# One ring of five banks for the scores and the first pass of prompt attention

### Which function is being tuned?

```python
def fox_attend(q, c_q, q_pos, k, v, c_k):
    s = jnp.einsum('bqhd,bkhd->bhqk', q, k).astype(jnp.float32) * (HEAD_DIM ** -0.5)
    s = s + jnp.swapaxes(c_q, 1, 2)[..., :, None] - jnp.swapaxes(c_k, 1, 2)[..., None, :]
    causal = jnp.arange(k.shape[1])[None, :] <= q_pos[:, None]
    s = jnp.where(causal, s, -jnp.inf)
    p = jax.nn.softmax(s, axis=-1)
    return jnp.einsum('bhqk,bkhd->bqhd', p.astype(v.dtype), v)
```

### Which lines change?

The five banks 0 to 4 are handed out in one ring, in the order in which TensorE uses them within a head. `score_bank` and the new `first_bank` hold the bank of each use. `holders` follows who used the bank before; a second table serves the scores of the last head, which has no first passes of a next head. In the part ahead of the first head, where first passes stand alone, a use waits for the earlier first pass on its bank. Nothing else is changed.

```diff
-    score_bank = [XB - SB + i if st_ not in first else XB - SB + (KG * st_ + i) % SB for st_ in range(NST) for i in range(KG)]
+    NXB = SB + NPRE
+    score_bank, first_bank = {}, {}
     uses = []
     for st_ in range(NST):
         ahead_, n0_, n1_ = first.get(st_, (0, 0, 0))
         cut_ = cuts(n0_, n1_)
         for i in range(KG):
-            uses.append(("score", 0, KG * st_ + i, score_bank[KG * st_ + i]))
-            uses += [("first", ahead_, m_, XB + m_ % NPRE) for m_ in range(cut_[i], cut_[i + 1])]
+            score_bank[KG * st_ + i] = len(uses) % NXB
+            uses.append(("score", 0, KG * st_ + i, len(uses) % NXB))
+            for m_ in range(cut_[i], cut_[i + 1]):
+                first_bank[m_] = len(uses) % NXB
+                uses.append(("first", ahead_, m_, len(uses) % NXB))
...
-                    dve.tensor_reduce(pm[:, b % 2, r, ch:ch + 1], c.bank[XB + n % NPRE][:, 0:w], AX.X, ALU.max
+                    dve.tensor_reduce(pm[:, b % 2, r, ch:ch + 1], c.bank[first_bank[n]][:, 0:w], AX.X, ALU.max
...
-                was, dh, m = held[kind, n]
+                was, dh, m = (held_last if h == NF - 1 and kind == "score" else held)[kind, n]
...
-                    bank_free(h, "first", n)
+                    if alone:
+                        pe.wait_ge(pre_max, at(NPR, 1, max([m + 1 for m in range(n) if first_bank[m] == first_bank[n]], default=0)))
+                    else:
+                        bank_free(h, "first", n)
                     q = slice(r * P, (r + 1) * P)
-                    bank = c.bank[XB + n % NPRE]
+                    bank = c.bank[first_bank[n]]
```

More of the change, by code:

```diff
@@ L954, in fox_prompt, with holders @@
         for i in range(KG):
-            uses.append(("score", 0, KG * st_ + i, score_bank[KG * st_ + i]))
-            uses += [("first", ahead_, m_, XB + m_ % NPRE) for m_ in range(cut_[i], cut_[i + 1])]
[L958 to L965, removed]
+            score_bank[KG * st_ + i] = len(uses) % NXB
[3 more added lines that the diff above has]
+                uses.append(("first", ahead_, m_, len(uses) % NXB))
+    def holders(is_last):
+        held_, latest = {}, {}
+        for turn_ in (-1, 0):
+            for kind_, ahead_, m_, bank_ in uses:
+                if turn_ == 0:
+                    if is_last and ahead_:
+                        continue
+                    k_, at_head, m2 = latest[bank_]
+                    held_[kind_, m_] = (k_, at_head - ahead_, m2)
+                latest[bank_] = (kind_, turn_ + ahead_, m_)
+        return held_
+    held, held_last = holders(False), holders(True)
     ROWS_MID = {4: 3, 8: 4, 13: 5, 19: 6, 26: 7}
@@ L1413, in bank_free, with first_pass @@
                     pe.wait_ge(pre_max, at(NPR, h + dh + 1, m + 1))
-            def first_pass(h, n0, n1):
+            def first_pass(h, n0, n1, alone=False):
                 for n in range(n0, n1):
@@ L1540, in _ @@
             pe.wait_ge(qone_set, 2)
-            first_pass(0, 0, pre_end[0])
+            first_pass(0, 0, pre_end[0], True)
             turn_first(1)
             turn_first(2)
-            first_pass(0, pre_end[0], pre_end[0] + 4)
+            first_pass(0, pre_end[0], pre_end[0] + 4, True)
             maxima_to_rows(0, 0)
-            first_pass(0, pre_end[0] + 4, pre_end[1])
+            first_pass(0, pre_end[0] + 4, pre_end[1], True)
             turn_first(3)
-            first_pass(0, pre_end[1], pre_end[1] + 4)
+            first_pass(0, pre_end[1], pre_end[1] + 4, True)
             pe.wait_ge(mrow_done, 1)
@@ L1551, in _ @@
             for g in range(4, NG):
-                first_pass(0, pre_end[1] + 2 * g - 4, pre_end[1] + 2 * g - 2)
+                first_pass(0, pre_end[1] + 2 * g - 4, pre_end[1] + 2 * g - 2, True)
                 turn_first(g)
```

### Where does the old version spend its time?

How to read it: one execution, slowest core, us unless ns; L and a number is a source line. 1 busy time by engine, 2 the same in 40 slices (tenths; PEclk the granted TensorE clock), 3 DMA queues, 4 the chain that set the end, 5 groups by cost and what they waited for, 6 DMA issues and landing times. The chain is left out here.

```text
span 3406.4 us, 43038 instructions
## 1 busy us (share of the span) xinstructions
PE 3137.2 (92%) x14908; PEld 2121.3 (62%) x14908; DVE 2003.0 (59%) x3301; ACT 988.5 (29%) x1969; POOL 695.6 (20%) x1307
## 2 busy tenths in 40 slices
PE   7999999999996999999999999999676896599998
PEld 6888888888775545454554454544343553388886
DVE  6434434434366887877778778786377564534443
ACT  1111111111112445444454444544233111122221
POOL 3474875875780000000000000000000000000000
PEclk9999999999997999999999999999877787699999
DMA  6545545545476202001020010100211786344541
GB/s 197 174 144 193 181 151 190 188 145 190 135 233 173 50 15 47 21 24 40 19 47 22 21 43 19 31 18 4 71 62 56 202 224 200 95 131 125 151 136 60
DMA packets 363217, 359.88 MB, mean 106 GB/s; under 512 B 178052, under 2 KB 305772, under 8 KB 363012
## 3 DMA queue, kind: packets, MB, share of 16 engines
q1 hardware_dynamic: 296226, 264.36, 27.0%
q10 hardware_dynamic: 61872, 74.09, 6.4%
q0 software_dynamic: 4928, 18.96, 1.4%
HBM read 257.61 MB, written 99.61 MB: 105 GB/s over the span
## 5 line engine op out<-in xcount | busy, mean ns | idle before, releaser
L1332 ACT ACTIVATE p<-bank,ncol 128x512 f32<-128x512 f32 (+1 forms) x864 | 532.7, 653 | 691.7 <-PE bank L1495 467.7
L1186 DVE TENSOR_REDUCE pm<-bank 128x1 f32<-128x512 f32 (+2 forms) x864 | 525.4, 640 | 198.3 <-PE bank L1425 155.4
L783 PE MATMUL bank<-xhi,whi 128*128 128x512 f32 x1024 | 412.2, 403 | 15.9 <-DVE wlo L614 14.8
L783 PE MATMUL bank<-xhi,wlo 128*128 128x512 f32 x1024 | 405.8, 396 | 0.0
L783 PE MATMUL bank<-xlo,whi 128*128 128x512 f32 x1024 | 404.8, 395 | 0.0
L1445 PE MATMUL bank<-p,v_tok 128*64 128x512 f32 (+2 forms) x1728 | 402.6, 572 | 0.9 <-ACT o_parts L1313 0.5
L1494 PE MATMUL bank<-qhi,kst 128*128 128x512 f32 (+1 forms) x864 | 375.3, 434 | 6.7 <-ACT p L1332 5.4
L1425 PE MATMUL bank<-kone,qone 66*128 66x512 f32 (+2 forms) x864 | 338.7, 409 | 19.5 <-DVE pm L1186 15.3
L1495 PE MATMUL bank<-qlo,kone 65*128 65x512 f32 (+1 forms) x864 | 328.5, 380 | 0.0
L1494 PEld LDWEIGHTS bank<-qhi,kst 128*128 128x128 f32 x864 | 163.3, 189 | 209.8 <-issue 128.2
L612 DVE CAST whi<-wraw 128x3072 fp32r<-128x3072 f32 (+2 forms) x64 | 106.6, 1665 | 293.9 <-PE bank L783 275.5
(11 more groups left out here) (396 smaller groups left out, 4840.2 us busy)
## 6 DMA issues: line engine op xcount, KB each, us to landing
wraw<-in_w_in SPq DMA_DIRECT2D x40, 1536.0 KB, 7.2
x_tok<-in_x_prompt SPq DMA_DIRECT2D x32, 512.0 KB, 5.5
wraw<-in_w_in SPq DMA_DIRECT2D x16, 1024.0 KB, 5.8
gate_t<-fstage ACTq DMA_DIRECT2D x64, 256.0 KB, 2.8
mx_x<-in_x_prompt SPq DMA_DIRECT2D x32, 512.0 KB, 3.7
out_y_prompt<-mx_xo ACTq DMA_DIRECT2D x32, 512.0 KB, 4.1
wraw<-in_w_in SPq DMA_DIRECT2D x8, 1560.0 KB, 8.3
ssm_consts<-st_part POOLq DMA_DIRECT2D x12, 1024.0 KB, 5.4
```

Of the source, the lines that this page charges most:

```text
L783: mm = pe.matmul(dst, lhsT, rhs, start=(k == 0 and ws is whi and xs is xhi), stop=(k == KD - 1 and ws is wlo))
L1186: dve.tensor_reduce(pm[:, b % 2, r, ch:ch + 1], c.bank[XB + n % NPRE][:, 0:w], AX.X, ALU.max).then_inc(pre_max, 1)
L1332: act.activation(p[:, n % PS, q0:512], c.bank[score_bank[n]][:, q0:512], ACT.Exp, bias=ncol[:, KG * r + i:KG * r + i + 1]).then_inc(ex, 1)
```

### How long did it take before?

| | |
|---|---|
| time, median of 3 runs | 3421.38 us (3412.9 to 3421.91) |
| profiled execution: its own time, span | 3408.44 us, 3406.4 us |
| TensorE matmul busy | 3137.2 us (92%) |
| VectorE busy | 2003.0 us (59%) |
| ScalarE busy | 988.5 us (29%) |
| exponentials, L1332, 864 | 532.7 us busy, 653 ns each |
| maxima, L1186, 864 | 525.4 us busy, 640 ns each |
| scores, L1494 and L1495, 864 each | 375.3 and 328.5 us busy |
| first pass, L1425, 864 | 338.7 us busy, 409 ns each |

### What did the forecast say?

TensorE was taken to set the pace in the prompt-attention stage, 206.33 us busy in 210. About 30 us gained less 12 lost gave net about 18, of which 15 were kept: 3406 us, between 3384 and 3430.

### What happened to the run time?

Run time went down by 0.68%.

| | before | after |
|---|---|---|
| time, median of 5 runs | 3418.92 us (3411.22 to 3421.91) | 3394.64 us (3390.82 to 3397.42) |
| profiled execution: its own time, span | 3408.44, 3406.4 us | 3392.45, 3390.3 us |
| attention loop, first score to the start of its last step, profiled | 1286.9 us | 1271.3 us |

The ratio is 0.9932, with a 95% interval of 0.9916 to 0.9949: 24 us less by the medians, 16 us by the two profiled executions, of which the loop over the heads holds 15.6.

What follows compares the result with a forecast made beforehand.

Steps and rivals of the forecast that it cites:

- Plain steps: Some 17 of 36 steps in each of six heads: scores' waits for exponentials all but vanish, 0.3 us each, about 30 us.
- Steps with four first passes: VectorE late after a query split or normalization: fourth score behind the late maximum; five a head at 0.4 us, 12 us lost.
- With five first passes: Steps where VectorE is late after a query split or normalization: last waits for same maximum as before, end does not move.
- The other side: VectorE, at 78%, becomes the limit; scores inherit first-pass waits in most steps, 0.2 us over 186 steps, ending near 3440 us.

Runs made afterwards that it cites:

- second comparison: The ring as changed, nothing edited, measured again on another chip beside the kernel before: 3391.2 us beside 3411.45, ratio 0.9943.

### Why was the prediction right?

It forecast 3406 us, 15 us less; measured were 24 us less (3418.92 to 3394.64 us), and 20 less in a second comparison (3411.45 to 3391.2). The direction and the main cause were right. Of the terms of the sum one was mis-sized, one came out right by other steps than it named, and one was missed; that they nearly make up for each other is luck.

Scores are read by ScalarE's exponential, first passes by VectorE's maximum; before, scores alternated between two banks and first passes between three. The main cause is that a score, above all the third of a step, no longer waits for the exponential of the score two before: of the 162 such waits counted before, 145 were the third score's, and in a plain step the matmuls behind one came 0.18 us earlier in the ring. With that one wait put back into the ring, the kernel took 3431.12 us, 20 us more than before the change on the same chip and 36 to 40 more than the ring, and 18 of the 19 steps that the ring had made shorter lost their gain. The wait put back cost 0.02 to 0.08 us a step more than the old one. With a wait at the same place that never holds the kernel took 3394.0. So neither the waiting instruction nor the shorter holes of the first passes (18.9 us in the ring for 49.4 before, and 18.8 with the old wait put back) carry the gain. Nor does a third bank for the scores, taken from the first pass: with three and two banks the kernel took 3478.83 us, since first passes stood 122.6 us for maxima in place of 49.4. The Trainium skill, page "Perfetto Trace Analysis", section "Optimizing Tensor Performance", Matmuls, advises to rotate independent matmul groups through different PSUM banks so that their evacuation overlaps; the trace agrees with 0.18 us in a plain step, and adds that the same five banks in another split cost 68 us.

Point by point:

- *Plain steps, in which VectorE is not late, gain 0.3 us, 17 a head, 30 us in all.* Right in kind, and the term that was mis-sized: 19 steps of a head became shorter, mostly by 0.14 to 0.20 us, 3.5 us a head, or 21 us. The 0.29 us was read from the hole between two weight loads. In the ring's timeline the load of 0.19 us runs under the matmul ahead of it and starts 0.23 us ahead of its own, so part of a hole costs nothing: in one plain step 0.36 us of hole was 0.18 us of matmul spacing.
- *Steps with four first passes in which VectorE is late lose 0.4 us, because the fourth score comes behind the late maximum; five a head, 12 us.* The size was right, 0.46 to 0.48 us in the three steps that normalize a block (18, 24, 31). The two others it counted did not lose: 25 was as long as before, since the step ahead, 0.48 us longer, had given VectorE time (with that step brought back to its old length by an exchange of two banks, 25 was 0.48 us longer), and 30 gained 0.24.
- *With five first passes and a late VectorE the end does not move.* True to 0.01 us in the normalizing steps 4, 6, 9 and 13; false behind a split of queries, where steps 7, 10 and 15 lost 0.11, 0.37 and 0.13 us. All losses came to 2.0 us a head, the 12 us that were forecast, by another set of steps. With the fourth score and the first pass behind it exchanging banks in these six steps, each went back to its old length, to 0.01 us; the kernel took 3392.23 us, no different from the ring, since about half of the loss moved to later steps, and in the profiled execution three more falls of the granted clock, 1.65 us each, hid the rest.
- *Missed: the last head's tail.* The sum took all six heads alike. But the last six steps of the last head have no first passes, and kept two score banks. With four there, and nothing else changed, the first five of them took 22.43 us for 26.24, as with the ring: 3.8 us, where the same five steps gained 0.3 in the other heads.
- *The other side: VectorE becomes the limit and takes the gain, near 3440 us.* Its own price does not come out: 0.2 us over 186 steps are 37 us, which end near 3458. It did not happen, at 164 of 210 us busy; but it showed in small, when all that the exchanged banks gave back in steps 18 and 24, 0.94 us a head, was lost again in 19 and 25.

Between the two profiled executions, steps at full clock account for 1.45 us in each of five heads and 5.4 in the last one, together 12.7 us. Two heads before the change had a step that a fall of the granted clock made 1.65 us longer, which the ring's did not have, and the ring had one elsewhere. That comes to about 14 us of the 16 between the profiled executions, and the clock is 1.65 of them. The 20 and 24 us of the medians are more; their intervals begin at 14 and 17 us. Part of this may be the clock: the first head alone took 211.43 us in one execution of the ring and 215.70 in another, whose first 11 us were at 1.2 GHz. In the second comparison the executions with the same mean granted clock lie 14 to 16 us apart: at 0.952 they took 3408.15 and 3408.57 us before and 3392.77 in the ring, at 0.950 3410.91 to 3415.31 (mean 3413.4) before and 3399.27 in the ring. Whether the ring brings a higher clock about, or had it by chance, stays open.

### What carries over to other kernels?

In this kernel a wait was worth what it delayed the next matmul, not the hole that the weight load showed: measure from matmul start to matmul start. When two users share a ring, every use waits for whoever held its bank before, however late that is, so look for the steps in which the slower reader is late (here VectorE behind a normalization or a split), and price those apart from the plain ones. Look also at the ends of a loop, where one of the users is absent and its banks lie idle.

### What did the runs show that was not expected?

In the kernel before, step 3 of the fifth head took 8.80 us, 1.6 more than in the second to fourth, because the granted clock fell within it. Busy time by engine (columns as in the rows of such a view ahead: clock after the counts), and the first pass ahead of the fall in the timeline:

```profile
2000.00:2004.00 4.00, 3.94 (x24) 2.14 (x19) 3.31 (x5) 1.64 (x3) 0.00 (x0) 1.00 0.31 81
2004.00:2006.00 2.00, 1.41 (x5) 0.79 (x5) 2.00 (x5) 1.24 (x3) 0.00 (x0) 1.00 0.13 34
2006.00:2009.00 3.00, 3.00 (x12) 1.63 (x13) 2.73 (x8) 0.18 (x1) 0.00 (x0) 0.50 0.21 49
```

```profile
2004.49 0.50 PE L1425 MATMUL bank<-kone,qone 66*128 66x512 f32 x1 [0.55 <-DVE pm L1186]
```

The clock was at its upper level, 2.4 GHz, up to 2006.00, and at the lower, 1.2 GHz, in the three microseconds from there. Ahead of the fall the loads of three first passes had stood 0.97, 0.27 and 0.41 us for maxima. These holes do not place the fall by themselves: in the fourth head the same loads stood 0.97, 0.26 and 0.41 us, and the clock stayed at 1.00. It struck step 3 in two heads before the change, in two with the tail alone changed, in one with the old wait put back and in three with the banks exchanged, but in none of the two traces of the ring and the one of the ring with the idle wait; both of the ring, and the one with the banks exchanged, had such a step, 1.64 to 1.70 us longer, in step 9 of the first head. One profile of each kernel (two of the ring) does not settle what places these drops; single executions may differ by a few of them.
